# GpSimd takes the residual addition of the three double norms, VectorE keeps the scaling and the low parts

### Which function is being tuned?

```python
def rmsnorm(x, gain):
    x32 = x.astype(jnp.float32)
    y = x32 * lax.rsqrt(jnp.mean(x32 * x32, axis=-1, keepdims=True) + RMS_EPS)
    return (y * gain.astype(jnp.float32)).astype(x.dtype)
...
        h = token_mixer(rmsnorm(x, norm_mix_pre[l]), ...)
        x = x + rmsnorm(h, norm_mix_post[l])
        h = memory_cross_attention(rmsnorm(x, norm_cross_pre[l]), rmsnorm(mem, mem_norm[l]), ...)
        x = x + rmsnorm(h, norm_cross_post[l])
        h = conv_glu_ffn(rmsnorm(x, norm_ffn_pre[l]), ...)
        x = x + rmsnorm(h, norm_ffn_post[l])
...
        h = _rmsnorm(x, norm_g)
        qa, ka, va, qb, kb, vb = _split(h @ w_in, EVEN_SPLITS)
```

### What was edited?

GpSimd adds tmp to x, on a new semaphore scaled_ready from VectorE; block_ready now comes from GpSimd. VectorE waits for the addition of block b-2 before it writes the tmp buffer again, and for the last two additions at the end. GpSimd's loop over the units is cut at the three norms. In the first norm its additions alternate with the subtractions for weight units, in the other two the eight additions stand in a row.

```diff
-            for n in range(RING):
-                lower(n, n + 1)
-            with pool.Fori(1, UNITS // RING) as i:
-                for k in range(RING):
-                    lower(k, RING * i + k + 1)
-            for n in range(UNITS // RING * RING, UNITS):
-                lower(n % RING, n + 1)
+            def lowers(n, end):
...
+            def add_block(b):
+
+                normed[0] += 1
+                pool.wait_ge(scaled_ready, normed[0])
+                pool.tensor_tensor(x[:, b, :], x[:, b, :], tmp[:, b % 2, :], ALU.add).then_inc(block_ready, 1)
+
+            memory, up, even = FIRST["memory"], FIRST["fup0"], FIRST["even_in"]
+            lowers(0, memory + 3)
+            for b in range(KT):
+                add_block(b)
+                lower((memory + 3 + b) % RING, memory + 4 + b)
+            lowers(memory + 11, up + 3)
+            for b in range(KT):
+                add_block(b)
+            lowers(up + 3, even + 3)
+            for b in range(KT):
+                add_block(b)
+            lowers(even + 3, UNITS)
...
             def add_normed(post, pre, b):
 
-                stt(tmp[:, b % 2, :], y[:, b, :], p_(post, b), rstd[:, :], ALU.mult, ALU.mult)
-                done(dve.tensor_tensor(x[:, b, :], x[:, b, :], tmp[:, b % 2, :], ALU.add), block_ready)
+                if b >= 2:
+                    take(block_ready)
+                stt(tmp[:, b % 2, :], y[:, b, :], p_(post, b), rstd[:, :], ALU.mult, ALU.mult, scaled_ready)
                 if b:
                     low(x, pre, xh, xl, b - 1)
+                if b == KT - 1:
+                    take(block_ready, 2)
```

More of the change, by code:

```diff
@@ L364, in build @@
         block_ready = sem("block_ready")
+        scaled_ready = sem("scaled_ready")
         high_made = sem("high_made")
@@ L463, in lower @@
                                    ALU.subtract).then_inc(unit_split, 1)
-            for n in range(RING):
-                lower(n, n + 1)
-            with pool.Fori(1, UNITS // RING) as i:
-                for k in range(RING):
-                    lower(k, RING * i + k + 1)
-            for n in range(UNITS // RING * RING, UNITS):
-                lower(n % RING, n + 1)
+            def lowers(n, end):
+                while n < end and n % RING:
+                    lower(n % RING, n + 1)
+                    n += 1
+                rounds = max(end - n, 0) // RING
+                if rounds:
+                    with pool.Fori(0, rounds) as i:
+                        for k in range(RING):
+                            lower(k, RING * i + (n + k + 1))
+                    n += RING * rounds
+                while n < end:
+                    lower(n % RING, n + 1)
+                    n += 1
+            normed = [0]
+            def add_block(b):
[14 more added lines that the diff above has]
+            lowers(even + 3, UNITS)
         @block.tensor
```

### What does the profiler show before the change?

One profiled execution on the slowest core, in us unless ns is written; L12 is line 12 of the kernel. 1 busy time (PEld: TensorE's weight loads), 2 busy tenths in 40 slices (PEclk: granted clock), 3 DMA queues, 4 the chain that ended last, 5 costly groups with the idle time before them and its releaser, 6 DMA issues.

```text
span 2356.5 us, 27011 instructions
## 1 busy us (share of the span) xinstructions
PE 2213.4 (94%) x9984; PEld 1732.2 (74%) x9984; DVE 1049.4 (45%) x1542; ACT 847.9 (36%) x1256; POOL 814.7 (35%) x343
## 2 busy tenths in 40 slices
PE   6788989879999998898899999999999998999999
PEld 5676357658888885574678888878878876888887
DVE  3455474666552525437533212235652575322121
ACT  5332343442221233345543323343432433433231
POOL 2322013414444442120244444443334223444443
PEclk9899999989999999999999999999999999999999
DMA  3212012212332242110123222332222222222333
GB/s 137 71 54 72 28 45 99 72 36 89 123 109 98 97 136 89 45 63 10 51 93 97 93 97 98 99 105 72 72 65 88 72 63 63 96 92 98 98 98 99
DMA packets 54966, 193.35 MB, mean 82 GB/s; under 512 B 6096, under 2 KB 6352, under 8 KB 54480
## 3 DMA queue, kind: packets, MB, share of 16 engines
q1 hardware_dynamic: 50400, 181.58, 23.7%
q10 hardware_dynamic: 4464, 10.36, 1.3%
HBM read 189.82 MB, written 2.10 MB: 81 GB/s over the span
## 4 chain that ended last, share of the span: by engine, by line
PE 72%; issue 14%; DVE 9%; POOL 4%; ACT 2%; DMA 0%; POOLq 0%; SPq 0%; DVEq 0%; ACTq 0%
PE gemm_ps L493 21%; PE gemm_ps L494 21%; PE gemm_ps L495 21%; POOL wl L462 4%; PE out_ps L860 2%; DVE tmp L1571 1%; DVE arena L1925 1%; DVE tmp L1932 1%; PE turn_ps L688 1%; DVE arena L1571 1%; PE score_ps L679 1%; DVE x L1593 1%; PE out_ps L698 1%; DVE xl L1571 1%; PE score_ps L852 1%
## 5 line engine op out<-in xcount | busy, mean ns | idle before, releaser
L462 POOL TENSOR_TENSOR wl<-raw,wh 128x1024 fp32r<-128x1024 f32 x339 | 814.5, 2404 | 1523.8 <-ACT wh L1087 1523.8
L493 PE MATMUL gemm_ps<-xh,wh 128*128 128x512 f32 x1512 | 616.1, 407 | 54.9 <-DVE xl L1571 21.7
L1087 ACT ACTIVATE wh<-raw 128x1024 fp32r<-128x1024 f32 x339 | 358.8, 1059 | 776.1 <-DMA raw<-w_in 751.1
L494 PE MATMUL gemm_ps<-xl,wh 128*128 128x512 f32 x1512 | 593.8, 393 | 0.0
L495 PE MATMUL gemm_ps<-xh,wl 128*128 128x512 f32 x1512 | 593.5, 393 | 0.0
L494 PE MATMUL gemm_ps<-arena_r,wh 128*128 128x512 f32 (+1 forms) x1124 | 432.4, 385 | 0.0
L493 PEld LDWEIGHTS gemm_ps<-xh,wh 128*128 128x128 f32 x1512 | 287.3, 190 | 137.1 <-issue 58.3
L493 PE MATMUL gemm_ps<-arena_r,wh 128*128 128x512 f32 (+1 forms) x868 | 334.6, 385 | 11.2 <-DVE arena_r L1576 10.2
L494 PEld LDWEIGHTS gemm_ps<-xl,wh 128*128 128x128 f32 x1512 | 287.5, 190 | 67.3 <-issue 9.9
L495 PE MATMUL gemm_ps<-arena_r,wl 128*128 128x512 f32 (+1 forms) x868 | 332.5, 383 | 0.0
L495 PEld LDWEIGHTS gemm_ps<-xh,wl 128*128 128x128 f32 x1512 | 286.9, 190 | 61.1
(11 more groups left out here) (309 smaller groups left out, 2042.1 us busy)
## 6 DMA issues: line engine op xcount, KB each, us to landing
raw<-w_in SPq DMA_DIRECT2D x339, 512.0 KB, 3.3
arena<-na_in ACTq DMA_DIRECT2D x14, 256.0 KB, 2.7
x<-x_in SPq DMA_DIRECT2D x8, 256.0 KB, 7.1
out<-x ACTq DMA_DIRECT2D x8, 256.0 KB, 2.8
arena<-alibi_in ACTq DMA_DIRECT2D x6, 256.0 KB, 3.5
con<-con_in SPq DMA_DIRECT2D x1, 1432.0 KB, 12.7
arena<-moba_in ACTq DMA_DIRECT2D x1, 1024.0 KB, 4.9
arena<-mem_in ACTq DMA_DIRECT2D x1, 1024.0 KB, 4.8
```

What stands on the lines that cost most here:

```text
L462: pool.tensor_tensor(wl[:, k, :], raw[:, k, :], wh[:, k, :].bitcast(F32), ALU.subtract).then_inc(unit_split, 1)
L493: pe.matmul(o, wh[:, n % RING, w], h[:, kt, 0:width], start=(kt == 0), stop=False)
L494: pe.matmul(o, wh[:, n % RING, w], l[:, kt, 0:width], start=False, stop=False)
L1087: act.activation(wh[:, k % RING, :], raw[:, k % RING, :], ACT.Copy).then_inc(high_split, 1)
```

### What were the times without the change?

| | us |
|---|---|
| time, median of 3 runs | 2359.19 (2358.59 to 2364.32) |
| profiled execution, its own time | 2358.33 |
| its span | 2356.5 |
| TensorE (PE) busy | 2213.4 (94%) |
| VectorE (DVE) busy | 1049.4 (45%) |
| GpSimd (POOL) busy | 814.7 (35%) |
| ScalarE (ACT) busy | 847.9 (36%) |
| chain that ended last: DVE, POOL | 9%, 4% |
| additions to x in the double norms | 24, from 402.0 to 910.5 |

### What was predicted before the run?

VectorE was taken to set the pace in the second and third double norm, taking turns with GpSimd. Those two norms' 7 us and the first's 3 made +10 us, less a little hidden: 2368 us, range 2361 to 2376.

### Faster or slower?

New time over old: 1.0056, so slower.

The kernel takes 2372.75 us (median of 5 runs, 2369.47 to 2374.97) against 2359.19 before: 13.6 us more, a ratio of 1.0056, 95% interval 1.0043 to 1.0069. The profiled execution of after is the fastest of its five, 2369.47 us against 2358.33 in the profile before, 11.1 us more; of those five its mean granted TensorE clock is the highest (0.973; the others have 0.971 or 0.972). The medians lie further apart than the two traces.

A forecast was written before the change was run, and what follows sets the result against it.

The forecast's parts named there:

- The main cause: In the double norms, VectorE is held up while GpSimd works on two operands, so the two engines take turns.
- That VectorE sets the pace of the late norms (the second and third double norm) and is held there: Second and third double norm: TensorE waits for each xl from VectorE, 2.30 us a block; GpSimd's work holds VectorE up.
- A block of the late norms at 2.6 us, 3.5 us a norm: Second and third double norm: a block costs about 2.6 us, 0.3 more than before; 3.5 us a norm, 7 for both.
- the ends of the chain: Second and third double norm: the addition stands alone at the ends with its two handovers, about 1 us more a norm.
- The first norm at +3 us: First double norm: GpSimd's 3.65 and VectorE's 1.9 take turns, about 5.2 us a block, 3 us more in eight blocks.
- the sum: All three double norms: +10 us, less a little that the turns may hide, giving 2368 us.
- The way to the other side: Second and third double norm: VectorE held only briefly, 11 us less in all, 2348 us; faster by over 0.3%: chance 0.08.

### Why was the prediction right, and which term was mis-sized?

The forecast was 2368 us, slower, range 2361 to 2376; measured were 2372.75, slower by 13.6.

**The main cause.** While GpSimd's additions and subtractions run, all of which read SBUF, VectorE's operations with two 128x512 inputs in SBUF that begin beside them stand still, and the addition moved from VectorE to GpSimd is longer there (1.27 us against 0.69). VectorE's low part takes 1.86 us beside it instead of 0.75. With one of VectorE's two operands taken from PSUM in all three norms, and all else as in the changed kernel, the low part took 0.75 beside the same addition, the time was 2360.48 us, 1.8 over before instead of 13.6, and the three norms together went from 11.4 us over before to 1.8 under. The Trainium skill, SBUF — State Buffer, section "Who interferes with whom", says that a VectorE instruction with two SBUF inputs contends with a GpSimd instruction that reads SBUF, and one with at most one SBUF input, outside certain faster modes, does not. These traces agree: 1.86 and 0.75 us.

**That VectorE sets the pace of the late norms (the second and third double norm) and is held there.** Right. It rested on a scaling in the trace before that took 1.62 us and ended 0.54 after GpSimd. After, each held low part there ends 0.54 to 0.56 after the addition. With VectorE still adding and GpSimd doing work of that size beside it that nobody used, the kernel took 2370.31 us, 11.1 over before: the hold costs time with no addition moved at all.

**A block of the late norms at 2.6 us, 3.5 us a norm.** Measured 2.69 us and 3.04 a norm. The addition was put at 1.25 and took 1.27. The block was a little longer than forecast, and the ends of the chain, put at 1 us a norm, cost less. With the late norms alone changed the kernel took 2365.08 us, 5.9 over before; forecast were 7.

**The first norm at +3 us.** This term was mis-sized: 5.3 us in the trace. The forecast added GpSimd's 3.65 and VectorE's 1.9, which make 5.55, and put a block at 5.2 without naming the overlap; it was 5.45, 0.64 more than before instead of 0.4. It did not follow one round of waits. In the 1.17 us in which ScalarE rounds a weight unit and GpSimd rests, VectorE could have scaled the next block, but did not: it waited 0.83 us for TensorE's result of a memory unit, which comes ahead of the scaling in its program. So the scaling fell into GpSimd's subtraction, took 2.23 us, and GpSimd waited 0.63 for it. The loop is ScalarE's rounding, the subtraction, the rest of the held scaling and the addition, 1.06 + 2.35 + 0.54 + 1.30 us, and handovers. With one operand in PSUM in that norm alone a block took 4.78 us and the norm 48.9 instead of 52.6; before it took 46.9. The 2.0 left are not the hold: 0.6 is the lone first addition, and one slow block makes most of the rest. Against the trace the late norms were put 0.9 us too high and this one 2.3 too low, so part of the sum's closeness is luck.

**What the sum left out.** The three norms lost 11.4 us in the trace, the medians 13.6. Where the other 2.2 arise is open, as only the fastest execution of the changed kernel has a trace, and its stretches outside the norms cost -0.2 us together. Executions of one and the same kernel differ with TensorE's mean granted clock: of 21 of the kernel before, the three at 0.970 or 0.971 took 2362.8 to 2364.9 us, the four at 0.974 or 0.975 took 2356.0 to 2358.9. With the first norm alone changed the kernel took 2368.11 us, 8.9 over before, of which 5.6 in the norm. That the longer first norm brings a lower clock behind it is not shown: from there to the second norm three kernels in which GpSimd adds in the first norm took 67.8, 68.0 and 68.7 us, but the whole change took 64.85 at the full clock, and the four kernels in which VectorE adds there took 66.55 to 66.70.

**The way to the other side.** The forecast gave a small chance that the addition holds VectorE only briefly and the late norms win up to 11 us. With the hold taken away they did win, but 1.9 and 1.5 us each in the trace, because then other waits set a block: VectorE waits for ScalarE's high part, and TensorE's three products and column sum come every 1.55 us. The kernel took 2356.92 us, 2.3 under before, with an interval that includes no change; in its trace 2.9 us of the gain come back behind the third norm, where the same matmuls were busy 2.6 us longer. So inside the late norms the hold turned a gain of 3.4 us into a loss of 6.1.

### What carries over to other kernels?

Before work is moved from VectorE to GpSimd, look in the trace for VectorE operations of the same form that ran beside GpSimd: if they are longer and end a fixed time after GpSimd, the two engines take turns there. The move then costs about GpSimd's duration and saves VectorE's, less what VectorE does before it is held: in the late norms 1.27 against 0.69 us, 0.58 more, of which 0.39 a block arrived. Count how many full-size inputs in SBUF the operations that stay on VectorE have; an operand in PSUM changes the answer. In a loop over several engines add up one round of waits, in program order, not busy times: an idle gap helps only an operation whose turn it is.

### What did the runs show of the hardware?

The hold works both ways. In the first norm of the whole change (start, duration):

```profile
404.81 0.75 DVE L1600 SCALAR_TENSOR_TENSOR tmp<-y_all,par,rstd 128x512 f32<-128x512 f32 x1
...
405.23 2.54 POOL L463 TENSOR_TENSOR wl<-raw,wh 128x1024 fp32r<-128x1024 f32 x1 [1.17 <-ACT wh L1116]
...
405.88 2.44 DVE L1600 SCALAR_TENSOR_TENSOR xl<-x,par,xh 128x512 fp32r<-128x512 f32 x1 [0.32 <-ACT xh L1141]
...
407.73 1.73 POOL L487 TENSOR_TENSOR x<-x,tmp 128x512 f32<-128x512 f32 x1
```

VectorE's scaling began 0.42 us before GpSimd's subtraction and was not held; the subtraction took 2.54 us where most take 2.35 to 2.40. The low part then waited for the subtraction, and GpSimd's next addition, which follows at once, took 1.73 us instead of 1.27: VectorE's waiting operation went first. The addition at 440.22 shows the same.

The operation with the earlier recorded start is not always the one that goes first. A scalar_tensor_tensor that started 0.05 us before GpSimd's addition was held for the whole of it (522.30 and 522.35, 1.86 us). A tensor_tensor that started 0.05 us before GpSimd's operation was not held (522.26 and 522.31, 0.69 us), and GpSimd's operation took 1.54 us; it was another operation than the addition, so the two cases differ in that too. Held operations of both kinds end about 0.54 or 0.55 us after GpSimd's (of the tensor_tensor the kernel before has one: it began at 433.12 beside a subtraction that ended at 435.32, and took 2.75 us), and alone they take 0.75 and 0.69 us. From this we estimate that they claim what is shared about 0.21 and 0.14 us after their start, the scalar_tensor_tensor later. The Trainium skill, SBUF — State Buffer, section "SBUF: two separate sides", says that whichever starts first gets the port pair; by the recorded starts the first of these two cases differs from that, and the measurement decides.

In the first norm TensorE waits for the square of block 0. With GpSimd adding, this wait grew from 1.45 to 2.10 us, and the 128x256 products behind it took 0.41 us instead of 0.28, at the lower of the clock's two levels (1.2 GHz: in the whole change the granted clock was 0.50 from 408.2 to 409.8). The first 13.5 us of the norm, from 396 or 396.5, had a granted clock of 1.00 before and 0.88 after (us, busy time and count of PE, PEld, DVE, ACT, POOL, then PEclk, DMA share, GB/s), before:

```profile
396.00:409.50 13.50, 11.73 (x89) 10.49 (x87) 9.94 (x10) 4.21 (x6) 3.23 (x2) 1.00 0.37 118
```

after:

```profile
396.50:410.00 13.50, 11.40 (x77) 10.02 (x76) 8.55 (x7) 2.70 (x4) 5.52 (x3) 0.88 0.36 118
```

With the first norm alone changed and one operand in PSUM, rows of PE there:

```profile
405.90 2.00 PE L570 MATMUL turn_ps<-sq,con 128*128 128x512 f32 x2 [2.10 <-ACT sq L1142]
...
408.13 0.41 PE L518 MATMUL gemm_ps<-arena_r,wl 128*128 128x256 f32 x1
...
409.55 0.28 PE L516 MATMUL gemm_ps<-arena_r,wh 128*128 128x256 f32 x1
```

TensorE stood idle for 2.10 us, before 1.45 at the same place, and the products ran slow until 409.2. That run's slow block of 5.84 us (408.40 to 414.24) follows directly. VectorE waited for a memory unit in it; that the unit came late for this reason is likely, and no run isolates it.
